# FFN gate and product one block later; mixer, prologue and seam reordered

## The chip, the cores and the metric

The kernel is one program that runs on the 8 cores of one Trainium2 chip. Each core computes one of the 8 prompt rows (2048 tokens) and 16 of the 128 sample sequences (8 tokens each). The metric is the device time of the slowest core in microseconds. Below it, all times are of one profiled execution unless said otherwise.

## The reference, cut to what matters

One layer: a token mixer of two head groups (HGRN2 and retention), then a gated feed-forward net (FFN) with a causal convolution of width 3 over positions, both added to the residual, then a last norm. Prompt rows start from zero state, sample sequences from given states.

```python
h = rmsnorm(x, w_norm1); proj = h @ w_in            # 1024 -> 4096: qa fa ia ga qb kb vb gb
f = lb + (1 - lb) * sigmoid(fa)                     # HGRN2: S = diag(f) S + (1-f) i^T, o = S^T q
oa = rmsnorm_head(o) * silu(ga)
qr, kr = rope(qb), rope(kb) * 128 ** -0.5           # retention: S = gamma S + k v^T, o = S^T q
ob = groupnorm_head(o) * silu(gb)
x = x + concat(oa, ob) @ w_out
h = rmsnorm(x, w_norm2); up = h @ w_ffn_in          # 1024 -> 5632
c = conv_b + sum(ext[:, j:j + nt] * conv_w[j] for j in range(3))   # ext: last 2 rows carried, then up
u, g = split(c); x = x + (silu(g) * u) @ w_ffn_out  # 2816 -> 1024
y = rmsnorm(x, w_norm_f)
```

The outputs are y for prompt and samples, and the new recurrent and convolution states.

## The kernel before, in words

A core has 17 tiles of 128 tokens: tile 0 of the order is the sample tile (its number is 16), the others are prompt tiles 0 to 15. There is no scheduler. Five programs are written out by hand, one for each engine (`sync` on SP, which only issues transfers; `pool` on POOL; `tensor` on PE; `scalar` on ACT; `vector` on DVE), and each engine runs its program in order. They meet at semaphores: `e.wait_ge(p_act, n)` waits until POOL has finished n products. So the order of the work is the order of the calls in each of the five programs.

**Mixer.** A prologue handles steps 0 to 2, then a loop `for i in range(3, 17)` projects tile i, scans and reads out tile k = i-2 and finishes tile k-1. On PE a step has, among others, the projections `Pf`, `Pq` (L880), `Prq`, `Prk`, `Pva`, `Pvb`, `Pgb`, `Pga` (L888), the scores `Psc` (L1003), the state update `Pu` (L1031), the readout `Po` (L1016, L1018), the transposition of the keys `PkT` (L957), the output projection `Py` (L1066), and for the sample tile, spread over the steps as units u, the readout `so` and the outer products `su` (L1099), which `uadd` on DVE (L1804) adds to the sample state. On ACT `onx` (L1382) normalises the readout with the factors that `mvp` on POOL makes (L644 to L660). POOL's step is `esc` (L675, scales a sample state), `rsx` (L614), `rs2` (L621), `rp`, `Sdec`, `mvp`. `Sadd` (L1736) adds the state update on DVE.

**FFN.** Four stages s of 512 prompt tokens. A stage has 22 blocks c; a block has two feature tiles of 128, numbered f = 44s + 2c (even: the gate g) and f + 1 (odd: u). For each, PE does 8 matmuls 128x512 (L1233) into one of four PSUM banks, ACT evicts it with the convolution's last tap to one of four buffers `cc[f % 4]` (L1562) and copies the last two columns aside (carry, L1567), DVE adds the two other taps (L1915, L1918), and in stages 1 to 3 POOL adds what the stage before left for the first two columns (L804; it counts `p_cv`). Then ACT makes `sgl`, the silu of the gate (L1532), and POOL the product `actT` (L823; it counts `p_act`). The even eviction of block c waits for the silu of block c-2, the odd one for the product of block c-2, as these free `cc[f % 4]`. In two of three blocks of stages 1 to 3 a feature tile of the sample tokens goes along (L1248, L1581, L1927, L828). In stage 0, `tail(c)` does what the mixer has left of tiles 14 to 16. After the 22 blocks comes the down projection `Pdn` (L1208) with the weight `Wfo`, tile by tile: 22 matmuls into each of two halves, and the first 22 wait one by one for the products. DVE adds the residual (L1946), ACT squares (L1601), POOL makes the last norm's factor (L751), DVE scales (`yx`, L1900).

```python
if f >= 4:                                   # ACT, ahead of the eviction L1562
    g = f - 4
    if g % 2: e.wait_ge(p_act, g // 2 + 1)
    else:     e.wait_ge(a_sgl, g // 2 + 1)
```

**Loads.** `load_win(m)` brings eight pieces of `w_in` (issued on POOL), L681 `Wout` (POOL), `load_sin` the sample states (SP, L419), `load_wfi` pieces of the FFN's up weight into the places of `w_in` pieces that are done with (POOL), `load_wfo` the down weight (POOL, L578), `load_r` residual tiles for the down projection (SP), and `wnf` is the last norm's weight (SP).

Of the kernel before, what the change touches and what calls it, by code (L numbers as in the profile page):

```python
# [10 lines left out]
ALU = mybir.AluOpType  # L11
# [37 lines left out]
def build_program():  # L49
# [306 lines left out]
    with contextlib.ExitStack() as stack:  # L356
# [49 lines left out]
        def sync(e):  # L406
# [108 lines left out]
            def load_r(r):  # L515
# [49 lines left out]
        def pool(e):  # L565
# [5 lines left out]

            def load_wfi(m):

                e.dma_start(out=Wfi[:, 2 * m:2 * m + 2].rearrange("p c k a f -> p c (k a f)"),
                            in_=w_fi_d[:, 2 * m + 2:2 * m + 4], max_dma_last_dim=8192).then_inc(l_wfi[m + 1], 16)

# [101 lines left out]
            rp(0)  # L678
            e.wait_ge(l_win[GB], 16)
            for hf in range(2):  # L680
                e.dma_start(out=Wout[:, hf].rearrange("p k n -> p (k n)"), in_=w_out_d[:, hf * 4096:(hf + 1) * 4096],  # L681
                            max_dma_last_dim=8192).then_inc(l_wout[hf], 16)
            rp(2)
            rsx(3)
            mvp(0)
            Sdec(1)
            esc(0)
            for i in range(3, 17):
                k, k1 = i - 2, i - 3
                for u in units(i - 1):  # L690
                    esc(u)
                if i == 16:
                    e.wait_ge(t_f, 17)
                    load_wfi(FA)
                if i + 1 <= 16:
                    rsx(i + 1)
                if k1 >= 0:
                    rs2(k1)
                if i == 16:
                    e.wait_ge(t_q, 17)  # L700
                    load_wfi(QA)
                    load_wfi(RQ)
                    load_wfi(RK)
                rp(i)
                if k + 1 < 16:
                    Sdec(k + 1)
                mvp(k)
                if i == 4:
                    e.wait_ge(d_q32, 1)
                    e.wait_ge(t_o, 2)  # L710
                    e.dma_start(out=W01[:].rearrange("p c k a f -> p c (k a f)"), in_=w_fi_d[:, 0:2], max_dma_last_dim=8192
                                ).then_inc(l_wfi[0], 16)
                if i == 16:
                    for m, t in ((VA, t_va), (VB, t_vb), (GA, t_ga), (GB, t_gb)):
                        e.wait_ge(t, 17)
                        load_wfi(m)

# [53 lines left out]
            def older(g):  # L771
# [14 lines left out]
                e.tensor_tensor(out=h0, in0=h0, in1=HS1[:], op=ALU.add).then_inc(p_hs, 1)  # L786

            for s in range(4):
                if s == 0:
# [4 lines left out]
                for c in range(22):  # L794
# [10 lines left out]

                    j = f // 2
                    e.wait_ge(a_sgl, j + 1)
                    if s > 0:
                        e.wait_ge(p_cv, f - 43)
                    else:  # L810
                        e.wait_ge(d_cv, f + 1)
                    if f == 1:

                        e.wait_ge(t_gb, 17)
                        e.wait_ge(t_qk, n_qk(16))
                        e.wait_ge(t_us, 32)
                        e.wait_ge(d_kT, 17)
                    if f == 39:
                        e.wait_ge(o_sin[0], 16 * n_sin(0))
                        e.wait_ge(o_sin[1], 16 * n_sin(1))  # L820
                    if c == 0 and s > 0:
                        e.wait_ge(t_dn, 2 * sum(len(DOWN[x]) for x in range(s)))
                    e.tensor_tensor(out=actT[:, c, :], in0=cc[f % 4][:], in1=sgl[j % 2][:], op=ALU.mult).then_inc(p_act, 1)  # L823
                    if q >= 0:
# [23 lines left out]
        def tensor(e):  # L848
# [281 lines left out]
            Pgb(0)  # L1130
            Pgb(1)
            so(0)
            su(0, 1)
            Pgb(2)
            so(1)
            su(1, 2)
            Pqk(2)
            T1(3)
            PkT(2)
            for i in range(3, 17):  # L1140
# [69 lines left out]
            for s in range(4):  # L1210
                if s > 0:
                    e.wait_ge(l_h2, 16 * s)
                for c in range(22):
# [5 lines left out]
                    for part in (1, 0):  # L1219
# [11 lines left out]
                        for k in range(8):  # L1231
                            w = W01[:, c, k, part, :] if c < 2 else Wfi[:, c - 2, k, part, :]
                            ins = e.matmul(bank(f % 4), lhsT=w, rhs=h2T[:, :, k, :], start=k == 0, stop=k == 7)  # L1233
                        ins.then_inc(t_up, 1)
                    q = sample_ft(s, c)
                    if q >= 0:
# [9 lines left out]
                        for k in range(8):  # L1246
                            w = W01[:, cS, k, pS, :] if cS < 2 else Wfi[:, cS - 2, k, pS, :]
                            ins = e.matmul(quarter(bk, 0), lhsT=w, rhs=h2S[:, k, :], start=k == 0, stop=k == 7)  # L1248
# [38 lines left out]
        def scalar(e):  # L1287
# [159 lines left out]
            vbx(2)  # L1447
            gax(0)
            gax(1)
            gax(2)  # L1450
            cast(0)
            gbx(0)
            gbx(1)
            sqx(3)
            sox(0)
            cast(1)
            xnx(3)
            gbx(2)
            sox(1)
            qkx(2)  # L1460
            ktx(2)
            onx(0)
            cast(2)
            for i in range(3, 17):
# [77 lines left out]
            for s in range(4):  # L1542
# [6 lines left out]
                for c in range(22):  # L1549
                    for part in (1, 0):  # L1550
# [57 lines left out]
        def vector(e):  # L1608
# [225 lines left out]
            Sadd(0)  # L1834
            stats(0)
            uadd(0)
            uadd(1)
            hTx(3)
            upre(2)
# [210 lines left out]
```

## Time and profile before

| what | value |
|---|---|
| median of 3 runs | 948.85 us (948.46 to 950.84) |
| the profiled execution's own time | 952.32 us |
| its span (core 6, the slowest; cores 943.0 to 950.6) | 950.6 us |
| PE busy | 881.3 us, 93% |
| DVE, ACT, POOL busy | 66%, 53%, 40% |
| granted clock, mean of core 6 | 0.989 |

The profile shows one execution. Its engines' busy shares are of the whole span, while the kernel has three quite different parts: the mixer with its prologue up to about 421 us, then four FFN stages, each followed by its down projection. PE starts the blocks of the stages at 421.10, 561.75, 687.82 and 810.94 us and the down projections at 517.73, 650.05, 773.17 and 896.34 us. So the rows are read part by part: the windows give the busy time of each engine in one stage, the timeline the order of instructions in it with the idle time ahead of each and what ended that, and the view of waits sums such idle times by pairs of lines.

### The profile page before, as it was taken

The numbers are of one execution on the slowest core, as the hardware profiler recorded it, in microseconds if no ns is written. First come the engines' busy times: TensorE is split into PE (matmuls) and PEld (weight loads), VectorE is DVE, ScalarE is ACT, GpSimd is POOL, SyncE is SP. The second block draws the span as 40 slices with busy tenths as digits, with TensorE's granted clock in tenths as the row PEclk, the third lists the DMA queues.
The fourth block names the chain that finished last, engine by engine and source line by source line (L and its number), as shares of the span: only waits on it lengthen the run. The fifth ranks groups of instructions, "written<-read, shape, count | busy, mean of one in ns | idle before, by whom it ended". The sixth has DMA issues, their size and how long they took to land.

```text
span 950.6 us, 20209 instructions; the slowest of 8 cores (943.0 to 950.6 us)
## 1 busy us (share of the span) xinstructions
PE 881.3 (93%) x5939; PEld 476.1 (50%) x5992; DVE 627.3 (66%) x1089; ACT 505.0 (53%) x1139; POOL 375.8 (40%) x728
## 2 busy tenths in 40 slices
PE   3987899999999999998999899999999999999997
PEld 2654566556656555554444344444444444444443
DVE  1856566767676767677777248885288872788822
ACT  3335666666676766657665125664166641566511
POOL 5015455555444444464543124443044430344401
PEclk9998999999999999999999899999999999999999
DMA  8998343222332233279999431001220011300012
GB/s 178 166 179 161 109 121 112 94 105 106 105 105 105 105 105 105 92 154 163 189 198 191 121 119 51 7 7 46 88 95 7 7 51 68 113 10 4 6 45 110
DMA packets 33208, 92.83 MB, mean 98 GB/s; under 512 B 3536, under 2 KB 9936, under 8 KB 33104
## 3 DMA queue, kind: packets, MB, share of 16 engines
q1 hardware_dynamic: 25776, 63.77, 19.5%
q0 software_dynamic: 7328, 27.79, 18.5%
q8 instruction: 52, 0.85, 0.4%
q14 instruction: 52, 0.43, 0.2%
HBM read 88.68 MB, written 30.65 MB: 126 GB/s over the span
## 4 chain that ended last, share of the span: by engine, by line
PE 41%; DVE 17%; issue 12%; ACT 12%; DMA 10%; POOL 5%; ACTq 1%; DVEq 1%; POOLq 0%; SPq 0%
PE ps L1208 16%; PE ps L888 10%; PE ps L1233 8%; DMA RA_win<-w_in 5%; DVE cc L1915 5%; DVE cc L1918 4%; ACT cc L1562 3%; ACT og L1384 2%; DVE Pc L1654 2%; DVE G L1644 2%; DVE S L1736 2%; PE ps L1066 1%; DMA Wfo<-w_fo 1%; ACT og L1382 1%; ACT ccS L1581 1%
## 5 line engine op out<-in xcount | busy, mean ns | idle before, releaser
L1233 PE MATMUL ps<-h2T,RA_wfi 128*128 128x512 bf16 x1280 | 287.3, 379 | 7.1 <-DVE cc L1918 7.1
L1233 PEld LDWEIGHTS ps<-h2T,RA_wfi 128*128 128x128 bf16 x1280 | 121.7, 98 | 152.1 <-issue 14.9
L888 PE MATMUL ps<-RA_win,hT 128*128 128x512 bf16 x783 | 182.5, 383 | 5.6 <-DMA RA_win<-w_in 3.7
L1208 PE MATMUL ps<-Wfo,actT 128*128 128x512 bf16 x688 | 154.0, 384 | 4.3 <-DMA Wfo<-w_fo 3.3
L1915 DVE SCALAR_TENSOR_TENSOR cc<-ps,convw,cc 128x511 f32<-128x511 f32 x176 | 131.2, 745 | 32.3 <-ACT carry L1567 30.4
L1918 DVE SCALAR_TENSOR_TENSOR cc<-ps,convw,cc 128x510 f32<-128x510 f32 x176 | 131.8, 749 | 19.0 <-DVE cc L1915 0.9
L1562 ACT ACTIVATE cc<-ps,convw 128x512 f32<-128x512 f32 x176 | 132.9, 778 | 20.2 <-PE ps L1233 14.7
L823 POOL TENSOR_TENSOR actT<-cc,sgl 128x512 bf16<-128x512 f32 x88 | 103.0, 1172 | 57.2 <-DVE cc L1918 46.8
L888 PEld LDWEIGHTS ps<-RA_win,hT 128*128 128x128 bf16 x816 | 77.8, 99 | 87.6 <-issue 8.0
L1532 ACT ACTIVATE sgl<-cc 128x512 bf16<-128x512 f32 x88 | 55.4, 630 | 120.8 <-POOL cc L804 101.3
L1208 PEld LDWEIGHTS ps<-Wfo,actT 128*128 128x128 bf16 x704 | 69.5, 99 | 88.1 <-issue 7.3
L1946 DVE TENSOR_TENSOR X<-ps,X 128x512 f32<-128x512 f32 x34 | 23.2, 691 | 111.5 <-PE ps L1208 111.5
L1601 ACT ACTIVATE xj<-X 128x1024 bf16<-128x1024 f32 x16 | 16.9, 1057 | 125.8 <-DVE X L1946 125.8
L804 POOL TENSOR_TENSOR cc<-cc,hl 128x2 f32<-128x2 f32 x132 | 25.7, 195 | 131.3 <-DVE cc L1918 131.3
L1066 PE MATMUL ps<-RA_wout,ogT 128*128 128x512 bf16 x269 | 62.7, 386 | 2.6 <-DMA RA_wout<-w_out 2.4
L1729 DVE TENSOR_TENSOR scm<-ps,cbf 128x1024 bf16<-128x1024 f32 x16 | 19.6, 1224 | 62.5 <-PE ps L1003 62.5
L751 POOL TENSOR_SCALAR st<-st 128x1 f32<-128x1 f32 x16 | 3.0, 190 | 126.1 <-ACT xj L1601 126.1
L1066 PEld LDWEIGHTS ps<-RA_wout,ogT 128*128 128x128 bf16 x272 | 26.7, 99 | 36.5 <-issue 7.6
L869 PE MATMUL ps<-hT,RA_win 128*128 128x128 bf16 x544 | 35.1, 227 | 2.4 <-DVE hT L1615 1.5
L614 POOL TENSOR_SCALAR st<-st 128x1 f32<-128x1 f32 x14 | 2.8, 197 | 84.6 <-ACT xn L1294 84.6
L869 PEld LDWEIGHTS ps<-hT,RA_win 128*128 128x128 bf16 x544 | 33.2, 102 | 2.8 <-issue 2.8
L621 POOL TENSOR_SCALAR st<-st 128x1 f32<-128x1 f32 x17 | 4.8, 282 | 72.3 <-ACT xn L1401 72.1
(186 smaller groups left out, 1359.9 us busy)
## 6 DMA issues: line engine op xcount, KB each, us to landing
RA_wfi<-w_fi POOLq DMA_DIRECT2D x10, 1024.0 KB, 19.8
X<-x SPq DMA_DIRECT2D x18, 512.0 KB, 3.9
x1s<-X SPq DMA_DIRECT2D x17, 512.0 KB, 3.1
X<-x1s SPq DMA_DIRECT2D x17, 512.0 KB, 3.2
RA_win<-w_in POOLq DMA_DIRECT2D x8, 1024.0 KB, 26.3
Sin<-ss SPq DMA_DIRECT2D x16, 512.0 KB, 5.1
nss<-Sin SPq DMA_DIRECT2D x16, 512.0 KB, 3.5
y<-X SPq DMA_DIRECT2D x16, 512.0 KB, 2.6
```

Source lines behind the costliest of these rows:

```text
L804: e.tensor_tensor(out=cv[:, 0:2], in0=cv[:, 0:2], in1=hl[:, gft, :], op=ALU.add).then_inc(p_cv, 1)
L823: e.tensor_tensor(out=actT[:, c, :], in0=cc[f % 4][:], in1=sgl[j % 2][:], op=ALU.mult).then_inc(p_act, 1)
L869: ins = e.matmul(quarter(fbank(i), h), lhsT=Win[:, FA, k, h * 128:(h + 1) * 128], rhs=hT[i % 3][:, k, :], start=k == 0, stop=k == 7)
L888: ins = e.matmul(bank(bk), lhsT=hT[i % 3][:, k, :], rhs=Win[:, m, k, :], start=k == 0, stop=k == 7)
L1066: ins = e.matmul(bank(ybank(k) + hf), lhsT=ogT[:, j, :], rhs=Wout[:, hf, j, :], start=j == 0, stop=j == 7)
L1208: return e.matmul(bank(dbank(nd)), lhsT=lhs, rhs=Wfo[:, c, hf * 512:(hf + 1) * 512], start=c == 0, stop=c == 21)
L1233: ins = e.matmul(bank(f % 4), lhsT=w, rhs=h2T[:, :, k, :], start=k == 0, stop=k == 7)
L1532: e.activation(out=sgl[j % 2][:], in_=cc[f % 4][:], func=AF.Silu).then_inc(a_sgl, 1)
L1562: e.activation(out=cv[:], in_=up, func=AF.Identity, scale=convw[:, 88 + gft:89 + gft], bias=convw[:, 132 + gft:133 + gft]).then_inc(a_cv, 1)
L1915: k = own.mark(e.scalar_tensor_tensor(out=cv[:, 1:512], in0=up[:, 0:511], scalar=w1, in1=cv[:, 1:512], op0=ALU.mult, op1=ALU.add))
L1918: e.scalar_tensor_tensor(out=cv[:, 2:512], in0=up[:, 0:510], scalar=w0, in1=cv[:, 2:512], op0=ALU.mult, op1=ALU.add).then_inc(d_cv, 1)
L1946: e.tensor_tensor(out=Xh, in0=bank(dbank(nd)), in1=Xh, op=ALU.add).then_inc(d_dn, 1)
```

## The change

Four parts, all of them a different order of the same calls.

- **FFN.** ACT makes the silu of block c-1 between the even and the odd eviction of block c, and not that of block c after its odd one. POOL makes the product of block c-1 after block c's two carried adds, and not that of block c. After the loop of a stage, the last silu and the last product follow.
- **Mixer loop.** PE does the readout `Po(k)` ahead of the sample outer products `su(u, i)`, and `PkT` between the two gate projections; ACT copies the transposed keys (`ktx`) ahead of the second gate (`gax`).
- **Prologue.** PE: `T1(3)` ahead of `so(0)`, `PkT(2)` ahead of `Pqk(2)`; ACT: `sqx(3)`, `xnx(3)` and `ktx(2)` earlier; DVE: `hTx(3)` ahead of `uadd(0)`; POOL issues the two `Wout` loads right after its memsets with no wait for the last `w_in` piece, and does `rsx(3)` ahead of `rp(2)`; SP's second sample-state load waits for the last `w_in` piece.
- **Seam to the FFN.** The pieces of the up weight go to other places of `w_in` (`wreg`), in the order in which the mixer is done with them; SP loads the residual tiles after the last piece of `Wfo`, and `wnf` after them.

```diff
@@ pool, prologue
             e.memset(qz[1][:], 0.0).then_inc(p_init, 1)
+            for hf in range(2):
+                e.dma_start(out=Wout[:, hf]...).then_inc(l_wout[hf], 16)
...
             rp(0)
-            e.wait_ge(l_win[GB], 16)
-            for hf in range(2):
-                e.dma_start(out=Wout[:, hf]...).then_inc(l_wout[hf], 16)
+            rsx(3)
             rp(2)
-            rsx(3)
@@ pool, FFN
+            def product(s, c):
+                f = 44 * s + 2 * c + 1
+                j = f // 2
+                e.wait_ge(a_sgl, j + 1)
+                if s > 0:
+                    e.wait_ge(p_cv, f - 43)
+                else:
+                    e.wait_ge(d_cv, f + 1)
...
+                e.tensor_tensor(out=actT[:, c, :], in0=cc[f % 4][:], in1=sgl[j % 2][:], op=ALU.mult).then_inc(p_act, 1)
...
-                    j = f // 2
-                    e.wait_ge(a_sgl, j + 1)
...
-                    e.tensor_tensor(out=actT[:, c, :], in0=cc[f % 4][:], in1=sgl[j % 2][:], op=ALU.mult).then_inc(p_act, 1)
+                    if c > 0:
+                        product(s, c - 1)
...
+                product(s, 21)
@@ tensor, mixer loop
                 Pq(i)
+                Po(k)
                 for u in units(i):
                     su(u, i)
-                Po(k)
...
                 Pgb(i)
+                PkT(i)
                 Pga(i)
-                PkT(i)
@@ scalar, FFN
-                        if f % 2 == 1:
-                            silu(f - 1)
+                        if part == 1 and c > 0:
+                            silu(f - 2)
...
+                silu(44 * s + 42)
@@ scalar, mixer loop
                 gbx(i)
+                ktx(i)
                 gax(i)
-                ktx(i)
@@ pool, seam
-                    for m, t in ((VA, t_va), (VB, t_vb), (GA, t_ga), (GB, t_gb)):
+                    for p, t in ((4, t_va), (5, t_vb), (6, t_gb), (7, t_ga)):
@@ sync
-            e.wait_ge(l_win[GA], 16)
+            e.wait_ge(l_win[GB], 16)
             load_sin(1)
-            e.wait_ge(l_win[GB], 16)
...
-            e.wait_ge(o_s, 16 * 8)
-            e.dma_start(out=wnf[:], in_=wnf_d).then_inc(l_wnf, 16)
...
+            e.wait_ge(l_wfo[4], 16)
             for r in range(3):
                 load_r(r)
+            e.wait_ge(o_s, 16 * 8)
+            e.dma_start(out=wnf[:], in_=wnf_d).then_inc(l_wnf, 16)
```

How the order of the instructions moves, at three places. POOL in the fourth FFN stage, blocks 4 and 5 (cc_92 and cc_93 are the even and odd buffer of block 4, cc_94 and cc_95 of block 5, sgl_96 and sgl_97 the two silu buffers), before:

```order
L804 TENSOR_TENSOR cc_92<-cc_92,hl_98 128x2 [waits d_cv]
L804 TENSOR_TENSOR cc_93<-cc_93,hl_98 128x2 [waits d_cv]
L823 TENSOR_TENSOR actT_90<-cc_93,sgl_96 128x512 [waits a_sgl,p_cv]
L828 TENSOR_TENSOR ccS_123<-ccS_123,HS_130 128x16x2 [waits p_hs,d_cvs]
L804 TENSOR_TENSOR cc_94<-cc_94,hl_98 128x2 [waits d_cv]
L804 TENSOR_TENSOR cc_95<-cc_95,hl_98 128x2 [waits d_cv]
L823 TENSOR_TENSOR actT_90<-cc_95,sgl_97 128x512 [waits a_sgl,p_cv]
```

and with the change:

```order
L832 TENSOR_TENSOR cc_92<-cc_92,hl_98 128x2 [waits d_cv]
L832 TENSOR_TENSOR cc_93<-cc_93,hl_98 128x2 [waits d_cv]
L814 TENSOR_TENSOR actT_90<-cc_95,sgl_97 128x512 [waits a_sgl,p_cv]
L840 TENSOR_TENSOR ccS_123<-ccS_123,HS_130 128x16x2 [waits p_hs,d_cvs]
L832 TENSOR_TENSOR cc_94<-cc_94,hl_98 128x2 [waits d_cv]
L832 TENSOR_TENSOR cc_95<-cc_95,hl_98 128x2 [waits d_cv]
L814 TENSOR_TENSOR actT_90<-cc_93,sgl_96 128x512 [waits a_sgl,p_cv]
```

Behind the two adds of block 4 there now stands the product of block 3 (cc_95, sgl_97), and that of block 4 (cc_93, sgl_96) stands behind both adds of block 5.

ACT in the same two blocks, before:

```order
L1562 ACTIVATE cc_92<-ps,convw_49 128x512 [waits t_up,a_sgl]
L1567 ACTIVATE carry_53<-ps 128x2
L1562 ACTIVATE cc_93<-ps,convw_49 128x512 [waits t_up,p_act]
L1567 ACTIVATE carry_53<-ps 128x2
L1532 ACTIVATE sgl_96<-cc_92 128x512 [waits p_cv,p_act]
L1581 ACTIVATE ccS_123<-ps,convw_49 128x128 [waits t_us2,a_sgs]
L1584 ACTIVATE scR_128<-ps 128x32 [waits p_hs]
L1562 ACTIVATE cc_94<-ps,convw_49 128x512 [waits t_up,a_sgl]
```

and with the change:

```order
L1575 ACTIVATE cc_92<-ps,convw_49 128x512 [waits t_up,a_sgl]
L1580 ACTIVATE carry_53<-ps 128x2
L1545 ACTIVATE sgl_97<-cc_94 128x512 [waits p_cv,p_act]
L1575 ACTIVATE cc_93<-ps,convw_49 128x512 [waits t_up,p_act]
L1580 ACTIVATE carry_53<-ps 128x2
L1594 ACTIVATE ccS_123<-ps,convw_49 128x128 [waits t_us2,a_sgs]
L1597 ACTIVATE scR_128<-ps 128x32 [waits p_hs]
L1575 ACTIVATE cc_94<-ps,convw_49 128x512 [waits t_up,a_sgl]
```

The silu between the evictions is that of the block before (sgl_97); no silu stands any more between the odd eviction of one block and the even one of the next.

PE in a step of the mixer loop, around the sample outer products (vblk, ktok_102), before:

```order
L880 MATMUL ps<-hT_72,RA_win 128x128 x31
L1099 MATMUL ps<-vblk_89,ktok_102 128x512 [waits d_vb,a_ktok,p_rp,d_S,d_us]
L1099 MATMUL ps<-vblk_89,ktok_102 128x512
L1016 MATMUL ps<-vv_103,scm_112 128x128 [waits d_scm,a_va,a_vb,p_Sb,d_x1]
L1018 MATMUL ps<-Sb_111,qkT_100 128x128
```

and with the change:

```order
L1029 MATMUL ps<-vv_103,scm_112 128x128
L1031 MATMUL ps<-Sb_111,qkT_100 128x128
L1112 MATMUL ps<-vblk_89,ktok_102 128x512 [waits d_vb,a_ktok,p_rp,d_S,d_us]
L1112 MATMUL ps<-vblk_89,ktok_102 128x512
L901 MATMUL ps<-RA_win,hT_72 128x512 [waits a_th,l_win4]
```

The outer products, which wait for `d_S` among others, now stand behind the sixteen matmuls of the readout and ahead of the next projection.

## Rows read from the trace of the kernel before

**Rows 1.** Waits of the whole span: total us, times, longest
```profile
ACT sgl L1532 <- POOL cc L804: 101.3, 66, 3.5
PE ps L1233 <- DVE cc L1918: 7.1, 17, 0.8
```

**Rows 2.** Windows, FFN stages 1 to 3: busy us per engine, granted clock, DMA share
```profile
core 6: us, PE busy (x) PEld busy (x) DVE busy (x) ACT busy (x) POOL busy (x), PEclk, DMA share, GB/s
561.75:650.05 88.30, 84.42 (x473) 40.90 (x473) 74.40 (x120) 51.80 (x140) 40.21 (x92) 1.00 0.08 30
687.82:773.17 85.35, 83.85 (x473) 41.01 (x473) 73.20 (x119) 51.76 (x139) 39.66 (x91) 1.00 0.10 32
810.94:896.34 85.40, 83.66 (x466) 40.45 (x465) 73.34 (x119) 51.76 (x139) 38.93 (x87) 1.00 0.09 30
```

**Rows 3.** Timeline, stage 1, two blocks: start, us, instruction, idle before and releaser
```profile
602.61 0.76 ACT L1562 ACTIVATE cc<-ps,convw 128x512 f32<-128x512 f32 x1
...
605.29 0.20 POOL L804 TENSOR_TENSOR cc<-cc,hl 128x2 f32<-128x2 f32 x1 [0.75 <-DVE cc L1918]
...
606.59 0.78 ACT L1562 ACTIVATE cc<-ps,convw 128x512 f32<-128x512 f32 x1
...
606.80 0.19 POOL L804 TENSOR_TENSOR cc<-cc,hl 128x2 f32<-128x2 f32 x1 [1.31 <-DVE cc L1918]
607.13 1.16 POOL L823 TENSOR_TENSOR actT<-cc,sgl 128x512 bf16<-128x512 f32 x1
```

**Rows 4.** Timeline, end of stage 0: POOL and ACT
```profile
517.04 0.81 POOL L578 DMA_DIRECT2D Wfo<-w_fo  x1 [7.21 <-DMA h2s<-h2st]
...
517.87 2.28 POOL L823 TENSOR_TENSOR actT<-cc,sgl 128x512 bf16<-128x512 f32 x2
519.14 0.78 ACT L1562 ACTIVATE cc<-ps,convw 128x512 f32<-128x512 f32 x1 [4.18 <-POOL actT L823]
```

**Rows 5.** Timeline, stage 2: the second block's odd eviction, and DVE's last norm
```profile
695.49 0.78 ACT L1562 ACTIVATE cc<-ps,convw 128x512 f32<-128x512 f32 x1 [0.74 <-PE ps L1233]
...
698.16 1.30 DVE L1900 SCALAR_TENSOR_TENSOR X<-X,st,wnf 128x1024 f32<-128x1024 f32 x1
```

**Rows 6.** Timeline, PE, first down projection
```profile
517.73 9.66 PE L1208 MATMUL ps<-Wfo,actT 128*128 128x512 bf16 x44
...
530.70 2.29 PE L1208 MATMUL ps<-Wfo,actT 128*128 128x512 bf16 x5 [3.31 <-DMA Wfo<-w_fo]
```

**Rows 7.** Windows, first down projection, after PE's longest wait in it
```profile
530.00:533.00 3.00, 2.29 (x5) 0.97 (x7) 0.69 (x1) 0.00 (x0) 0.00 (x0) 0.50 0.52 201
533.00:540.00 7.00, 6.79 (x25) 2.83 (x25) 1.39 (x2) 1.15 (x2) 0.74 (x2) 0.76 0.00 1
```

**Rows 8.** Timeline, two mixer steps: POOL's last operation of `mvp` and ACT's `onx`
```profile
256.26 1.15 ACT L1382 ACTIVATE og<-ps,mv 128x128 bf16<-128x128 f32 x4
...
279.75 0.20 POOL L660 TENSOR_TENSOR mv<-pw,mv 128x4 f32<-128x4 f32 x1
280.10 1.14 ACT L1382 ACTIVATE og<-ps,mv 128x128 bf16<-128x128 f32 x4
...
303.17 0.20 POOL L660 TENSOR_TENSOR mv<-pw,mv 128x4 f32<-128x4 f32 x1
...
303.78 1.16 ACT L1382 ACTIVATE og<-ps,mv 128x128 bf16<-128x128 f32 x4
```

**Rows 9.** Waits of the whole span: PE in the mixer
```profile
PE ps L1099 <- DVE S L1736: 6.9, 12, 0.8
...
PE ps L1003 <- issue: 5.1, 13, 0.4
```

**Rows 10.** Timeline, prologue: POOL's issue of `Wout`, PE, SP and ACT
```profile
67.87 1.46 POOL L681 DMA_DIRECT2D RA_wout<-w_out  x2 [19.13 <-DMA RA_win<-w_in]
...
92.80 3.47 PE L1066 MATMUL ps<-RA_wout,ogT 128*128 128x512 bf16 x8 [2.41 <-DMA RA_wout<-w_out]
...
98.09 1.06 ACT L1418 ACTIVATE Sinb<-Sin 128x1024 bf16<-128x1024 f32 x1 [8.76 <-DMA Sin<-ss]
```

More of the change, by code:

```diff
@@ L256, in nth, with wreg @@
         return {15: 17, 16: 16}.get(k, k + 1)
+    def wreg(p):
+        return (FA, RQ, RK, QA, VA, VB, GB, GA, 8, 9)[p]
     def xslot(k):
@@ L570, in load_win, with load_wfi @@
                             ).then_inc(l_win[m], 16)
-            def load_wfi(m):
+            def load_wfi(p):
+                m = wreg(p)
                 e.dma_start(out=Wfi[:, 2 * m:2 * m + 2].rearrange("p c k a f -> p c (k a f)"),
-                            in_=w_fi_d[:, 2 * m + 2:2 * m + 4], max_dma_last_dim=8192).then_inc(l_wfi[m + 1], 16)
+                            in_=w_fi_d[:, 2 * p + 2:2 * p + 4], max_dma_last_dim=8192).then_inc(l_wfi[p + 1], 16)
             def load_wfo(j, ca, cb):
@@ L610, in pool @@
             e.memset(qz[1][:], 0.0).then_inc(p_init, 1)
+            for hf in range(2):
+                e.dma_start(out=Wout[:, hf].rearrange("p k n -> p (k n)"), in_=w_out_d[:, hf * 4096:(hf + 1) * 4096],
+                            max_dma_last_dim=8192).then_inc(l_wout[hf], 16)
             def rsx(i):
@@ L678, in pool @@
             rp(0)
-            e.wait_ge(l_win[GB], 16)
-            for hf in range(2):
-                e.dma_start(out=Wout[:, hf].rearrange("p k n -> p (k n)"), in_=w_out_d[:, hf * 4096:(hf + 1) * 4096],
-                            max_dma_last_dim=8192).then_inc(l_wout[hf], 16)
+            rsx(3)
             rp(2)
-            rsx(3)
             mvp(0)
@@ L693, in pool @@
                     e.wait_ge(t_f, 17)
-                    load_wfi(FA)
+                    load_wfi(0)
                 if i + 1 <= 16:
@@ L699, in pool @@
                 if i == 16:
+                    e.wait_ge(t_rk, 17)
+                    load_wfi(1)
+                    load_wfi(2)
                     e.wait_ge(t_q, 17)
-                    load_wfi(QA)
-                    load_wfi(RQ)
-                    load_wfi(RK)
+                    load_wfi(3)
                 rp(i)
@@ L713, in pool @@
                 if i == 16:
-                    for m, t in ((VA, t_va), (VB, t_vb), (GA, t_ga), (GB, t_gb)):
+                    for p, t in ((4, t_va), (5, t_vb), (6, t_gb), (7, t_ga)):
                         e.wait_ge(t, 17)
-                        load_wfi(m)
+                        load_wfi(p)
             def tail(c):
@@ L786, in older @@
                 e.tensor_tensor(out=h0, in0=h0, in1=HS1[:], op=ALU.add).then_inc(p_hs, 1)
+            def product(s, c):
[6 more added lines that the diff above has]
+                    e.wait_ge(d_cv, f + 1)
+                if f == 1:
+                    e.wait_ge(t_ga, 17)
+                    e.wait_ge(t_qk, n_qk(16))
+                    e.wait_ge(t_us, 32)
+                    e.wait_ge(d_kT, 17)
+                if f == 39:
+                    e.wait_ge(o_sin[0], 16 * n_sin(0))
+                    e.wait_ge(o_sin[1], 16 * n_sin(1))
+                if c == 0 and s > 0:
+                    e.wait_ge(t_dn, 2 * sum(len(DOWN[x]) for x in range(s)))
+                e.tensor_tensor(out=actT[:, c, :], in0=cc[f % 4][:], in1=sgl[j % 2][:], op=ALU.mult).then_inc(p_act, 1)
             for s in range(4):
@@ L804, in pool @@
                             e.tensor_tensor(out=cv[:, 0:2], in0=cv[:, 0:2], in1=hl[:, gft, :], op=ALU.add).then_inc(p_cv, 1)
-                    j = f // 2
-                    e.wait_ge(a_sgl, j + 1)
[L808 to L822, printed above, removed]
-                    e.tensor_tensor(out=actT[:, c, :], in0=cc[f % 4][:], in1=sgl[j % 2][:], op=ALU.mult).then_inc(p_act, 1)
+                    if c > 0:
+                        product(s, c - 1)
                     if q >= 0:
@@ L1131, in tensor @@
             Pgb(1)
+            T1(3)
             so(0)
@@ L1136, in tensor @@
             su(1, 2)
+            PkT(2)
             Pqk(2)
-            T1(3)
-            PkT(2)
             for i in range(3, 17):
@@ L1231, in tensor @@
                         for k in range(8):
-                            w = W01[:, c, k, part, :] if c < 2 else Wfi[:, c - 2, k, part, :]
+                            w = W01[:, c, k, part, :] if c < 2 else Wfi[:, 2 * wreg(c // 2 - 1) + c % 2, k, part, :]
                             ins = e.matmul(bank(f % 4), lhsT=w, rhs=h2T[:, :, k, :], start=k == 0, stop=k == 7)
@@ L1246, in tensor @@
                         for k in range(8):
-                            w = W01[:, cS, k, pS, :] if cS < 2 else Wfi[:, cS - 2, k, pS, :]
+                            w = W01[:, cS, k, pS, :] if cS < 2 else Wfi[:, 2 * wreg(cS // 2 - 1) + cS % 2, k, pS, :]
                             ins = e.matmul(quarter(bk, 0), lhsT=w, rhs=h2S[:, k, :], start=k == 0, stop=k == 7)
@@ L1448, in scalar @@
             gax(0)
+            sqx(3)
             gax(1)
             gax(2)
+            xnx(3)
             cast(0)
@@ L1453, in scalar @@
             gbx(1)
-            sqx(3)
             sox(0)
             cast(1)
-            xnx(3)
             gbx(2)
             sox(1)
+            ktx(2)
             qkx(2)
-            ktx(2)
             onx(0)
@@ L1835, in vector @@
             stats(0)
+            hTx(3)
             uadd(0)
             uadd(1)
-            hTx(3)
             upre(2)
```

## The prediction

> **What bounds the kernel now.** I read the windows of the FFN stages first, then the waits summed over the span, then the order of instructions inside two blocks, and last the places that the change touches in mixer and prologue.
>
> PE is busy 84.42 of 88.30 us, 83.85 of 85.35 and 83.66 of 85.40 in stages 1 to 3 [rows 2]. So PE nearly bounds a stage: 22 blocks of some 3.83 us of PE, while a block takes 88.30/22 = 4.01 in stage 1 and 3.88 in stages 2 and 3. What stretches it is seen in the waits: ACT's silu waits 101.3 us for POOL's carried add, in all 66 blocks of these stages, and PE waits for DVE to free a bank, 7.1 us in 17 times [rows 1]. It is one loop per block: even eviction, DVE's taps, carried add, silu, next even eviction; two such evictions stand 606.59 - 602.61 = 3.98 us apart [rows 3]. The change takes this loop away: most of what there is to win is 7.1 us (3.88 + 1.50 + 1.74, span less PE's busy time) [rows 2].
>
> In the mixer two steps from one `onx` to the next take 23.84 and 23.68 us. `onx` starts 0.15 us after POOL's last `mvp` operation in the one (279.75 + 0.20 to 280.10), and 0.41 us after it in the other [rows 8]. So POOL's chain ends there last or 0.26 us ahead of the last.
>
> **FFN, the loop that replaces the old one.** The odd eviction of block c+1 waits for the product of block c-1, as before. Only now this product stands on POOL behind the carried add of block c's odd tile, and that needs DVE's taps on block c's odd tile, which need its eviction. So from one odd eviction to the next there is a new loop of a single block; before, the product of c-1 had come a block earlier and the same wait spanned two blocks. Its length: eviction to carried add 605.29 - 602.61 = 2.68 us (an even tile's; the odd tile goes through the same lines, and by then DVE is done with the even tile's taps, since these run while ACT waits for the product), the add 0.20, the product 1.16 [rows 3], and product's end to ACT's start 0.13 (517.87 + half of 2.28, to 519.14) [rows 4]. Sum **4.17 us**. If the product starts after the add as late as today (606.80 to 607.13, thus 0.13 more [rows 3]) it is 4.30. I take 4.17, since today's product waits for that very add, and the moved one for an add of the block before. Either is over today's 3.88 to 4.01. In stage 0 there are no adds, so the loop isn't there.
>
> The stage's length: in stage 2 the second block's odd eviction comes at 695.49 - 687.82 = 7.67 us after the start. From there 20 turns x 4.17 = 83.4 bring the last one to 91.1, and DVE's 1.30-us last norm [rows 5] falls into the loop; DVE has 4.17 - 73.20/22 = 0.84 us to spare per block, so it delays by 0.5: 91.6. PE may run two banks ahead and starts the down projection about 4 us before, does 20 matmuls at 9.66/44 = 0.22 us [rows 6] up to 92.0, and waits for the last product but one, which ends 2.68 + 0.20 + 1.16 = 4.04 after the eviction: 95.6. So PE waits **about 3.6 us**. The 24 matmuls left of the first tile take 5.3: 100.9. Today it is 85.35 + 9.66 = 95.0 in stage 2, 95.1 in stage 3 and 98.0 in stage 1. So +5.9, +5.8 and +2.9: **+14.6 us**. With 4.30 it is 60 x 0.13 = 7.8 more; at 4.02, as much shorter as the one row is longer, 9 less. Those are the ends.
>
> **The clock at the stages' ends.** Today PE waits 3.31 us once in the first down projection [rows 6]. After it the granted clock is 0.50 over 2.29 us of work and 0.76 over 6.79 [rows 7], so 2.29 x 0.5 + 6.79 x 0.24 = 2.8 us are lost, the lower level being 1.2 GHz and the full one 2.4. Three new waits of about 3.6 us cost nothing to 3 x 2.8 = 8.4. I take **+6**: the wait is of the size of the one shown, but it may come in two pieces, for the products of the last two blocks.
>
> Within the stages PE would wait 4.17 - 3.83 = 0.34 us per block. Today's 17 waits for a bank, up to 0.8 us long [rows 1], left the granted clock at 1.00 in all three windows [rows 2], so I add nothing. The Trainium skill speaks against that ("TensorE: Matmul & The Clock Gate", section "A second HAM failure mode: psum-queue depth-cycling"): there, a kernel that cycles through PSUM banks with short idle spells between groups of matmuls lost throughput to a clock that went back and forth. By the trace the sum stays, by the rule it grows by the third rival's price.
>
> **Mixer loop.** `su` waits 6.9 us for `Sadd` in 12 steps [rows 9]; moved behind the readout, that wait is covered by sixteen matmuls. `PkT` and `ktx` earlier let the scores follow sooner. But POOL's chain comes next at once: the mean of the two gaps over it, (0 + 0.26)/2 = 0.13 us, times 12 steps gives **-1.6**. If POOL's chain itself moves up, since DVE's and ACT's inputs to it come earlier, the end is 6.9 + 5.1 = 12 us, both of PE's waits [rows 9]; the other end is 0.
>
> **Prologue.** `Wout` is issued at 67.87 after POOL had waited 19.13 us, and PE waits 2.41 us for it at 92.80 and then takes 3.47 us for 8 matmuls [rows 10], at 0.22 each 1.8: 1.7 lost at the lower clock. Issued earlier, both go: **-4.1**. The other end is ACT's wait of 8.76 us for sample states [rows 10], which must come through the same DMA engines; POOL's scaling of them is no longer behind its wait, so that -8.8 is possible, and 0, if `Wout` only takes the place of other loads. The later SP load, the reorders of `hTx`, `T1`, `sqx` and `xnx` feed step 3, and what they bring is in this end.
>
> **Seam.** In stage 0 POOL's tail work now stands behind the product of the block before. At the end POOL waited 7.21 us for the stored activations before it could issue a piece of `Wfo`; the two products behind that came late, and ACT's eviction waited 4.18 us [rows 4]. PE paid 3.31 us for the `Wfo` piece [rows 6] and 2.8 for the clock. If the issue comes a block earlier, up to 6.1 is won; but POOL's hold then falls on a product which an earlier eviction waits for, which may cost what is not hidden of its 4.18: I allow 1.5. I take **-2.5**. The pieces of the up weight are costed at nothing: they stay behind the same POOL work, and PE has no wait for them. The loads of residual tiles and `wnf` are needed after the first tile's down projection only; were they late, the first `X` add would show it.
>
> **Sum.** 14.6 + 6 - 1.6 - 4.1 - 2.5 = +12.4. The profiled execution's own time is 952.3, 0.4% above the median of 948.85; its span is 950.6. So 964.7 against that execution, and **961.3 us** on the median.
>
> **Rivals.**
>
> - *PE becomes the bound (other side).* If the new loop takes less than 3.80 us (83.66/22), because the odd eviction's wait is met in time, the stages shrink to PE's busy time: -7.1, and with -8.2 of mixer, prologue and seam 948.85 - 15.3 = **933.5**. For it: the old loop is gone for certain. Against it: 2.68 + 0.20 + 1.16 are three row values on one chain with no slack in it.
> - *The mixer gives its waits back in full.* -12 in place of -1.6 and -8.8 in place of -4.1 with the FFN as forecast: 961.3 - 10.4 - 4.7 = **946.2**. For it: the waits are there [rows 9]. Against it: `onx` follows POOL [rows 8].
> - *The clock goes back and forth within the stages.* If one wait in three of 66 blocks drops it, 22 x (2.8 less the 1.0 us that three blocks have to spare) = 40: **1001**. Against it: clock 1.00 through today's waits. The page cited above is its source.
> - *The new loop, but no clock loss:* **955.3**, a part of the forecast's case.
> - *The change does not do what it says:* if POOL's loads of the up weight still stand behind its other work, the new places win nothing; costed so above.
>
> **Chances.** The forecast's mechanism (loop over 4.0) 0.71, PE bound 0.11, mixer in full 0.10, clock within stages 0.04, smaller mishaps 0.04. About 0.3%, 2.8 us, can be told from no change: faster is below 946.0, slower above 951.7. Faster: PE bound, and half of the mixer's case: 0.16. Same: the other half, and the forecast with its terms at their low ends: 0.11. Slower: 0.73. The range reaches from the mixer's case, 946, to the forecast with the 4.30-us loop and the full clock loss (7.8 + 2.4), rounded up by the seam's 1.5: 973. It leaves out PE bound, the clock's case and a little more.
>
> **What would show it.** Right: odd evictions in stages 1 to 3 wait for `actT` about 0.4 us or more in nearly every block and stand 4.1 to 4.3 us apart; silu's 101.3 us of waiting for the carried add are gone; stages 1 to 3 take 3 to 6 us more to the end of their first down-projected tile; PE waits over 3 us for a product at each end, with a lower clock behind. Wrong: blocks at 3.8 us, or a mixer step well under 23.6 us.

## The result, and the profile after

The changed kernel takes 967.11 us, the median of 4 runs (965.83 to 968.73); the kernel before, on the same chip, 949.65 (948.46 to 950.84). The ratio is 1.0185, 95% interval [1.0163, 1.0207]: slower by 17.5 us. Forecast were 961.3 us, slower by 12.4, with a range of 946 to 973. Below, a difference to the kernel before is taken from the ratio, which leaves out executions in which the cores of a die show a lower granted clock and a longer time. The profiled execution took 967.47 us of its own, with a span of 965.9 on core 6.

Where the time is, by the starts of PE's first block of each stage and of the down projections, in the two profiles:

| part | before, us | after, us | difference |
|---|---|---|---|
| up to stage 0 | 421.10 | 414.55 | -6.55 |
| stage 0 and its down projection | 96.63 + 44.02 | 103.02 + 38.67 | +6.39 - 5.35 |
| stage 1 and its down projection | 88.30 + 37.77 | 88.41 + 42.51 | +0.11 + 4.74 |
| stage 2 and its down projection | 85.35 + 37.77 | 87.88 + 42.56 | +2.53 + 4.79 |
| stage 3 to the end | 85.40 + 54.26 | 87.55 + 60.75 | +2.15 + 6.49 |

The sum is +15.3; the last three lines alone are +20.8. The table is of core 6, the slowest in both. The first two lines differ from core to core: by the median of the eight cores stage 0 starts at 417.97 before and 413.76 after (-4.2), takes 96.56 and 100.07 (+3.5), and its down projection 42.92 and 38.75 (-4.2).

The waits of the whole span (total us, times, longest) show the trade. The silu's 101.3 us for the carried add [rows 1] are gone but for 1.1, and in their place stands the odd eviction's wait for the product. Of the 62 waits in the first line, two are in stage 0; the other 60 fall in the 66 blocks of stages 1 to 3 and make 98.7 us:

```profile
ACT cc L1575 <- POOL actT L814: 107.9, 62, 6.7
...
ACT og L1395 <- POOL mv L669: 11.2, 12, 1.4
...
PE ps L1246 <- DVE cc L1932: 9.9, 17, 4.3
PE ps L1221 <- POOL actT L814: 9.4, 3, 3.5
```

The timeline of one block of stage 2 (start, us, instruction, idle before it and what ended that):

```profile
716.32 0.78 ACT L1575 ACTIVATE cc<-ps,convw 128x512 f32<-128x512 f32 x1 [1.58 <-POOL actT L814]
...
717.27 0.75 DVE L1929 SCALAR_TENSOR_TENSOR cc<-ps,convw,cc 128x511 f32<-128x511 f32 x1 [0.33 <-ACT carry L1580]
...
719.01 0.20 POOL L832 TENSOR_TENSOR cc<-cc,hl 128x2 f32<-128x2 f32 x1 [1.74 <-DVE cc L1932]
...
719.17 1.16 POOL L814 TENSOR_TENSOR actT<-cc,sgl 128x512 bf16<-128x512 f32 x1
...
720.42 0.78 ACT L1575 ACTIVATE cc<-ps,convw 128x512 f32<-128x512 f32 x1 [1.58 <-POOL actT L814]
```

Here is the new loop, link by link: from the odd eviction to the carried add 2.69 us, 0.16 to the product's start, 1.16 the product, 0.09 to the next odd eviction. That is 4.10; forecast were 2.68 + 0.20 + 1.16 + 0.13 = 4.17.

The same stages in the view of windows (as [rows 2]): PE takes longer for the same work, and the clock stays at 1.00.

```profile
556.24:644.65 88.41, 85.77 (x474) 39.85 (x473) 72.58 (x120) 52.68 (x142) 38.44 (x91) 1.00 0.08 30
687.16:775.04 87.88, 85.78 (x473) 39.82 (x473) 71.36 (x119) 52.00 (x140) 37.98 (x90) 1.00 0.09 31
817.60:905.15 87.55, 85.43 (x465) 39.39 (x465) 71.91 (x118) 51.76 (x138) 37.11 (x86) 1.00 0.09 29
```

At the stages' ends PE does some 20 matmuls and waits for the product. The timeline of PE at the three places:

```profile
644.65 4.26 PE L1221 MATMUL ps<-Wfo,actT 128*128 128x512 bf16 x19
651.81 8.32 PE L1221 MATMUL ps<-Wfo,actT 128*128 128x512 bf16 x30 [2.90 <-POOL actT L814]
...
782.32 8.03 PE L1221 MATMUL ps<-Wfo,actT 128*128 128x512 bf16 x29 [3.02 <-POOL actT L814]
...
912.88 8.22 PE L1221 MATMUL ps<-Wfo,actT 128*128 128x512 bf16 x24 [3.46 <-POOL actT L814]
```

and the windows behind these waits, with the granted clock in the third column from the right:

```profile
651.80:660.10 8.30, 8.29 (x30) 3.42 (x32) 1.29 (x2) 0.00 (x0) 1.18 (x2) 0.79 0.00 0
782.30:790.40 8.10, 8.08 (x30) 3.34 (x31) 1.23 (x2) 0.00 (x0) 1.19 (x2) 0.80 0.01 2
912.90:921.00 8.10, 8.10 (x25) 3.09 (x26) 0.01 (x1) 0.00 (x0) 0.94 (x1) 0.64 0.00 0
```

At 0.22 us each, 30, 29 and 24 matmuls would take 6.6, 6.4 and 5.3 us; they took 8.32, 8.03 and 8.22. So 1.7 + 1.6 + 2.9 = 6.2 us went to the clock and 9.4 to the waits. Together that is nearly the whole of what the last three down projections lost, 16.0.

Stage 0 lost 6.39 us. Its end in the timeline of POOL, ACT and PE, the counterpart of [rows 4]:

```profile
508.98 0.81 POOL L583 DMA_DIRECT2D Wfo<-w_fo  x1 [12.92 <-DMA h2s<-h2st]
509.81 2.28 POOL L814 TENSOR_TENSOR actT<-cc,sgl 128x512 bf16<-128x512 f32 x2
511.08 0.78 ACT L1575 ACTIVATE cc<-ps,convw 128x512 f32<-128x512 f32 x1 [6.71 <-POOL actT L814]
...
513.77 3.57 PE L1246 MATMUL ps<-h2T,RA_wfi 128*128 128x512 bf16 x8 [4.26 <-DVE cc L1932]
517.57 38.84 PE L1221 MATMUL ps<-Wfo,actT 128*128 128x512 bf16 x172 [0.22 <-issue]
```

POOL now waits 12.92 us for the stored activations (7.21 before), ACT behind it 6.71 (4.18 before), and, unlike before, PE behind that: 4.26 us, and then 8 matmuls that take 3.57 us, 1.8 more than at 0.22 us each (granted clock 0.50). In exchange PE has no wait for `Wfo` in the first down projection (last line; before, [rows 6]).

In the mixer, `onx` (as [rows 8]) now waits for POOL:

```profile
275.07 1.14 ACT L1395 ACTIVATE og<-ps,mv 128x128 bf16<-128x128 f32 x4 [1.23 <-POOL mv L669]
...
298.50 1.14 ACT L1395 ACTIVATE og<-ps,mv 128x128 bf16<-128x128 f32 x4 [0.78 <-POOL mv L669]
```

In the prologue PE has no wait for `Wout` any more, but its two waits for ACT's casts of the sample states grow from 0.53 and 2.08 us to 6.00 and 1.30. Behind the 6.00 the granted clock is 0.50 from 79.9 to 82.8 and 0.56 from there to 86.3 (PE's timeline; the 32 matmuls 128x128 of the second line took 1.95 us before):

```profile
79.96 0.27 PE L1096 MATMUL ps<-vv,scmS 128*128 128x128 bf16 x1 [6.00 <-ACT Sinb L1431]
...
82.83 3.42 PE L882 MATMUL ps<-hT,RA_win 128*128 128x128 bf16 x32
```

### The profile page after: what moved, and what is told of

It is laid out like the page before. It is cut to its first block, busy times and chain, and to the rows that moved or that the text cites. A ratio compares the mean times of both kernels' runs of the same rounds, so it can differ in the third digit from the quotient of the medians.

```text
span 965.9 us, 20196 instructions; the slowest of 8 cores (957.2 to 965.9 us)
## 1 busy us (share of the span) xinstructions
PE 887.4 (92%) x5926; PEld 472.5 (49%) x5992; DVE 618.6 (64%) x1089; ACT 506.6 (52%) x1139; POOL 373.2 (39%) x728
## 4 chain that ended last, share of the span: by engine, by line
PE 27%; DVE 19%; POOL 18%; issue 14%; DMA 11%; ACT 9%; DVEq 1%; POOLq 1%; ACTq 1%; SPq 0%
PE ps L1221 16%; POOL actT L814 6%; DVE cc L1929 6%; PE ps L1246 5%; DMA RA_win<-w_in 5%; DVE cc L1932 5%; DMA h2s<-h2st 4%; POOL S L675 2%; ACT og L1397 2%; POOL mv L667 2%; PE ps L901 2%; DVE Pc L1668 2%; DVE G L1658 2%; ACT og L1395 2%; POOL qtok L641 1%
## 5 line engine op out<-in xcount | busy, mean ns | idle before, releaser
L1246 PE MATMUL ps<-h2T,RA_wfi 128*128 128x512 bf16 x1280 | 295.8, 380 | 13.2 <-DVE cc L1932 9.9
L1575 ACT ACTIVATE cc<-ps,convw 128x512 f32<-128x512 f32 x176 | 137.5, 782 | 142.6 <-POOL actT L814 107.9
L1246 PEld LDWEIGHTS ps<-h2T,RA_wfi 128*128 128x128 bf16 x1280 | 118.8, 98 | 167.9 <-issue 43.3
L1221 PE MATMUL ps<-Wfo,actT 128*128 128x512 bf16 x688 | 158.8, 391 | 10.4 <-POOL actT L814 9.4
L901 PEld LDWEIGHTS ps<-RA_win,hT 128*128 128x128 bf16 x816 | 75.8, 98 | 87.6 <-issue 9.8
L757 POOL TENSOR_SCALAR st<-st 128x1 f32<-128x1 f32 x16 | 3.0, 190 | 137.0 <-ACT xj L1615 137.0
L623 POOL TENSOR_SCALAR st<-st 128x1 f32<-128x1 f32 x14 | 2.8, 197 | 102.2 <-ACT xn L1307 102.2
L1629 DVE TENSOR_TENSOR hT<-ps,small 128x1024 bf16<-128x1024 bf16 x17 | 20.8, 1224 | 22.2 <-PE ps L872 22.1
```

The source lines that it names most:

```text
L901: ins = e.matmul(bank(bk), lhsT=hT[i % 3][:, k, :], rhs=Win[:, m, k, :], start=k == 0, stop=k == 7)
L1221: return e.matmul(bank(dbank(nd)), lhsT=lhs, rhs=Wfo[:, c, hf * 512:(hf + 1) * 512], start=c == 0, stop=c == 21)
L1575: e.activation(out=cv[:], in_=up, func=AF.Identity, scale=convw[:, 88 + gft:89 + gft], bias=convw[:, 132 + gft:133 + gft]).then_inc(a_cv, 1)
```

## The experiments

All do the same work in another order. Ratios are to the kernel before, on the same chip, with 95% intervals.

**One part of the change at a time.** `e1_ffn_alone` is the kernel before with the FFN's silu and product moved; `e2_all_but_ffn` is the changed kernel with these two where they were:

```diff
-                    if c > 0:
-                        product(s, c - 1)
+                    product(s, c)
...
-                        if part == 1 and c > 0:
-                            silu(f - 2)
+                        if f % 2 == 1:
+                            silu(f - 1)
```

> The kernel before with the FFN part of the change alone (silu and product one block later). Theory (new one-block loop of 4.17 us and PE's wait for the last product but one): stages 1 to 3 and their down projections 20 to 21 us longer together than in the kernel before, odd evictions waiting for the product in nearly all of their blocks, and in stage 0 the hold by POOL's late weight load one block earlier in PE's order; 970 to 975 us in all, 1.022 to 1.027 of the kernel before. Rival (the FFN order costs little, and the loss comes from the reordered loads and mixer): within 5 us of the kernel before.

Measured: 971.29 us, ratio 1.0243 [1.0228, 1.0257], +23.0 us. As the theory had it; in its profile ACT waits for the product in 60 of the 66 blocks of stages 1 to 3, 98.8 us in all, and PE 9.4 us in 3 down projections. At the end of stage 0 PE waits ahead of its last 8 matmuls, and then goes through the first down projection with no wait for `Wfo`, though SP's loads are where they were:

```profile
516.92 3.57 PE L1240 MATMUL ps<-h2T,RA_wfi 128*128 128x512 bf16 x8 [5.02 <-DVE cc L1926]
520.28 38.93 PE L1215 MATMUL ps<-Wfo,actT 128*128 128x512 bf16 x176
```

The rival falls: the FFN's order alone loses more than the whole change does.

> The whole change but the FFN part (silu and product where they were). Theory: mixer and prologue keep their 6.5 us, stages 1 to 3 are as before, and stage 0 too: 943 us, 0.993 of the kernel before. Rival (the reordered loads of the seam cost stage 0 its 6.4 us): stage 0 near 103 us and no gain, 949 to 950.

Measured: 939.63 us, ratio 0.991 [0.9896, 0.9923], 8.5 us less than before: more than expected. Stage 0 takes 96.4 us, as before, and the first down projection 38.0 in place of 44.0: the wait for `Wfo` is gone. So the rest of the change wins, and the seam has a share in it.

**Where the FFN's loss lies.** `e3_product_first` moves the product ahead of the two adds and leaves the late silu:

```diff
+                    if s > 0 and c > 0:
+                        product(s, c - 1)
                     for part in (1, 0):
...
-                    if c > 0:
+                    if s == 0 and c > 0:
                         product(s, c - 1)
```

> The changed kernel, with one thing moved: in stages 1 to 3 POOL makes the product of block c-1 ahead of block c's two carried adds, not behind them; the late silu stays. Theory (the wait is for the adds that stand ahead of the product): the odd eviction no longer waits, a block takes PE's 3.83 us, stages 1 to 3 take 84 to 85 us and PE doesn't wait 3 us in the down projection; 967 less 20.8 less up to 7: 939 to 947 us. Rival (the late silu between the evictions is what delays): blocks stay over 4.0 us, 960 to 967.

Measured: 936.13 us, ratio 0.9869 [0.9849, 0.9888], below the expected 939. Its windows of stages 1 to 3 (same columns):

```profile
556.14:638.82 82.68, 82.68 (x474) 41.15 (x473) 73.45 (x123) 55.85 (x145) 40.22 (x94) 1.00 0.09 32
676.80:759.48 82.68, 82.68 (x474) 41.14 (x473) 73.55 (x124) 55.88 (x145) 40.81 (x94) 1.00 0.10 33
797.46:879.69 82.23, 82.23 (x465) 40.71 (x464) 73.38 (x123) 55.63 (x144) 39.41 (x90) 1.00 0.09 32
```

PE is busy for the whole of each stage. One product moved past two adds of 0.2 us makes 31.0 us by the medians, 30 by the ratios. The late silu, which e3 keeps, is harmless; the loop was closed by the product's place. That the late silu is what takes the old loop away fits, but no run moves it alone.

**The wait at the stages' ends.** `e4_down_split20` leaves the FFN as changed and only lets PE do 20 and not 21 matmuls of either half ahead of the rest:

```diff
-                    for c0_, c1_ in ((0, 21), (21, 22)):
+                    for c0_, c1_ in ((0, 20), (20, 22)):
```

> The changed kernel, with PE's order in the first down-projected tile of stages 1 to 3 split at block 20 and not 21: 20 matmuls into each half ahead of the last two of each, so that 4.4 us of work cover the wait for the last product but one. Theory (waits of 2.9 to 3.5 us and the clock lost behind them are 9.4 + 6.3 us of the loss): stages 1 to 3 keep their 88 us, the down projections return to about 37.8, 967 less 15.7: 951 to 952 us. Rival (the clock falls for the slow blocks and not for this wait): only the waits go, 957 to 958. Rival (the wait moves to the last product): 963 to 967.

Measured: 951.39 us, ratio 1.0032 [1.002, 1.0044], 15.7 us below the changed kernel's 967.1 by the medians and 14.5 by the ratios, as the theory said. PE goes through the down projection with no wait (its timeline):

```profile
643.01 38.15 PE L1221 MATMUL ps<-Wfo,actT 128*128 128x512 bf16 x176
681.00 1.24 PE L1246 MATMUL ps<-h2T,W 128*128 128x512 bf16 x5
```

while stages 1 to 3 keep 88.22, 87.70 and 87.40 us. So the clock fell for that wait and not for the slow blocks, and nothing moved on to the last product.

**The hold in stage 0.** `e5_first_tail18` is e3 with POOL's last `Wfo` load one block later:

```diff
-                elif c == 17:
+                elif c == 18:
                     e.wait_ge(t_xn2, 17)
                     e.wait_ge(o_h2, 16 * 12)
```

> The kernel of e3_product_first with one more thing moved: POOL's last load of the down weight, with its waits, stands one block later in stage 0 (tail of block 18, not 17), so that what is queued behind it is the product that was queued there in the kernel before. Theory (that hold, a block early, makes PE wait 4.3 to 5.0 us in stage 0 and do 8 matmuls at the lower clock): the wait goes, stage 0 takes 96 to 97 us, 936 less 5 to 6: 930 to 931 us. Rival (the load is then late for the down projection): stage 0 gains, the first down projection waits 3 us and loses 3 to the clock, 936.

Measured: 928.93 us, ratio 0.979 [0.9777, 0.9803], 7.2 us less than e3 and better than the expected 930 to 931. PE's wait is down from 4.54 to 2.24 us, at full clock, and the load is not late. First e3, then e5, PE's timeline at the end of stage 0:

```profile
513.51 3.57 PE L1248 MATMUL ps<-h2T,RA_wfi 128*128 128x512 bf16 x8 [4.54 <-DVE cc L1934]
516.88 39.43 PE L1223 MATMUL ps<-Wfo,actT 128*128 128x512 bf16 x176
```

```profile
500.42 10.52 PE L1248 MATMUL ps<-h2T,RA_wfi 128*128 128x512 bf16 x48 [2.24 <-DVE cc L1934]
510.99 37.94 PE L1223 MATMUL ps<-Wfo,actT 128*128 128x512 bf16 x172
```

**Prologue and mixer by themselves.** `e6_prologue_alone` and `e7_mixer_alone` put one of these parts into the kernel before:

```diff
 e6:
+            for hf in range(2):
+                e.dma_start(out=Wout[:, hf]...).then_inc(l_wout[hf], 16)
...
-            e.wait_ge(l_win[GB], 16)
-            for hf in range(2):
-                e.dma_start(out=Wout[:, hf]...).then_inc(l_wout[hf], 16)
...
 e7:
+                Po(k)
                 for u in units(i):
                     su(u, i)
-                Po(k)
```

> The kernel before with the prologue part alone (early output-weight loads, the reorders of steps 0 to 3, second state load a weight later). Theory (the PE wait for the output weight and its lower clock go): the first steady step's normalisation 3 us earlier, the rest as before: 945 to 947 us, 0.995 to 0.998. Rival (all of the 6.5 us ahead of the FFN is the prologue's): 942 to 943.

Measured: 948.44 us, ratio 0.9993 [0.9984, 1.0003], 0.7 us less and not told from no change. Less than the expected 945 to 947. Its first steady `onx` starts at 109.12, 3.2 us earlier than in the profile before (112.34), but only 1.9 earlier than in that of e1 (111.03), which has the old prologue too.

> The kernel before with the mixer loop's part alone (readout ahead of the outer products, keys between the gates). Theory (POOL's chain to the normalisation comes next): 0.25 us per step for 12 steps and 0.5 at the end, 945 to 946.5 us, with the normalisation waiting for POOL in each step. Rival (no wait takes their place): 12 us less, 937.

Measured: 947.91 us, ratio 0.9983 [0.9974, 0.9993], 1.6 us less, which falls short of the expected 945 to 946.5. By its profile 12 steps take 284.8 us, 23.73 each. Before it is 23.92, with one step of 24.85 among them; e1 and e6, which have the old loop, come to 23.82 and 23.84. So a step gains 0.1 to 0.2 us. The rival falls: POOL's chain is next, as `onx` now waits for it 15 times, 15.7 us in all.

**The sample-state load.** `e8_first_tail18_sin_ga` is e5 with SP's second state load back on the earlier weight piece:

```diff
+            e.wait_ge(l_win[GA], 16)
+            load_sin(1)
             e.wait_ge(l_win[GB], 16)
-            load_sin(1)
             load_sin(2)
```

> The kernel of e5_first_tail18 with the second sample-state load back where it was (one weight piece earlier). Theory (the load a piece later makes ACT's cast and PE's sample readout wait 6 us, all of it on the path of step 3): 2 to 5 us less than e5_first_tail18. Rival (the prologue is bound by the sum of its transfers): within 1 us of e5_first_tail18.

Measured: 926.36 us, ratio 0.9764 [0.9752, 0.9777], 2.6 us less than e5, as the theory had it. If that move costs as much in e6, the rest of the prologue brings 0.7 + 2.6 = 3.3 us; no run has the rest alone.

**The seam.** `e9_seam_alone` is the kernel before with the seam's part, `e10_sp_order_alone` with nothing but SP's later loads of residual tiles and `wnf`:

```diff
+            e.wait_ge(l_wfo[4], 16)
             for r in range(3):
                 load_r(r)
```

> The kernel before with the seam's part alone (places and order of the up weight's pieces; residual tiles and last norm's weight loaded after the down weight). Theory (what is left of the 9.1 us of e2_all_but_ffn after 0.7 for the prologue alone and 1.6 for the mixer alone is the seam's: the 3.3 to 3.9 us wait for the down weight in the first down projection and the clock behind it): 6 to 7 us less than the kernel before, 943, ratio 0.993, with no such wait. Rival (the wait goes only because mixer and prologue are earlier too): 948 to 949.

Measured: 944.71 us, ratio 0.9953 [0.994, 0.9965], 4.5 us less; less than the expected 6 to 7, with the wait gone.

> The kernel before with two moves on SP alone: residual tiles after the last piece of the down weight, and the last norm's weight behind them. Theory (those four loads of 512 KB share the engines with the store that POOL waits for and with the down weight): all of the gain of e9_seam_alone, 943. Rival (the order of the up weight's pieces brings it): 949.

Measured: 944.23 us, ratio 0.996 [0.9936, 0.9985], the same within the intervals: SP's order brings the gain, and the new places of the up weight nothing that can be told. The view of transfers says how. Before, in the stretch around the load (KB each, us to landing):

```profile
X<-x1s SPq DMA_DIRECT2D x3, 512.0 KB, 20.5
...
Wfo<-w_fo POOLq DMA_DIRECT2D x1, 768.0 KB, 13.3
...
h2s<-h2st SPq DMA_DIRECT2D x1, 256.0 KB, 10.9
```

and in e10:

```profile
X<-x1s SPq DMA_DIRECT2D x3, 512.0 KB, 6.5
...
Wfo<-w_fo POOLq DMA_DIRECT2D x1, 768.0 KB, 7.7
...
h2s<-h2st SPq DMA_DIRECT2D x1, 256.0 KB, 9.1
```

The piece of `Wfo` lands 5.6 us sooner after its issue and the store that POOL waits for 1.8 sooner, when the loads that nobody needs yet don't stand ahead of them. That they share the DMA engines is the reading of these landing times; which of the four loads matters is not shown.

**One block more.** `e11_first_tail19_sin_ga` moves the load of e8 from the tail of block 18 to that of 19.

> The kernel of e8_first_tail18_sin_ga with POOL's last load of the down weight another block later (tail of block 19). Theory (PE waits 0.9 to 2.2 us less in stage 0, as the hold is over before the products that matter): 1 to 2 us less than e8_first_tail18_sin_ga, 924.5 to 925.5. Rival (the load is then late and the first down projection waits): 927 to 930.

Measured: 926.19 us, ratio 0.9757 [0.9743, 0.9771], the same as e8: neither the gain nor the loss that was expected. PE's wait for a bank at the end of stage 0, 0.94 us in e8, is gone, but the wait for a piece of the up weight is 1.91 in place of 0.39. e8 and e11 beat both kernels, by 22 to 23 us the one before and by 41 the changed one.

## Why the prediction came out as it did

- **The new loop** was right in its mechanism and nearly in size: 4.17 us forecast, 4.10 measured; stages and waits +14.6 forecast, 4.8 + 9.4 = 14.2 measured. e3 shows that the place of the product behind the adds makes it. (The lower end, 4.02, is 0.15 below 4.17 and not the 0.13 that its reason gives; nothing in the sum or the range rests on it.)
- **The clock at the stages' ends**: +6 forecast, 6.2 measured. e4 shows that the wait is its cause, since there the blocks are as slow and the clock stays.
- **The clock within the stages**: nothing forecast, 1.00 measured in all three windows, through 15 waits for a bank of 0.28 to 0.60 us. The Trainium skill ("TensorE: Matmul & The Clock Gate", section "A second HAM failure mode: psum-queue depth-cycling") tells of a kernel in which short idle spells between groups that cycle through banks made the clock go back and forth; this one's didn't.
- **What the old loop cost** was put too low: "most of what there is to win is 7.1 us". e3 got the three stages to 82.68, 82.68 and 82.23, 11.5 us less than before. PE's busy time, which the prediction took for PE's work, was too long a floor: 83.66 to 84.42 us before for as many matmuls, at the same clock of 1.00, as take 82.2 to 82.7 in e3. The rival on the other side, 933.5, comes near to e3's 936.1 by luck: the stages gave 11.5 for its 7.1, and the hold in stage 0, sized at 1.5 in its seam term, cost 7.2 (e5).
- **Mixer loop**: -1.6 forecast, -1.6 measured alone (e7, interval -0.7 to -2.5), and `onx` waiting for POOL in each step is the reason given.
- **Prologue**: the term -4.1 was too large; alone it brought 0.7. PE's wait for `Wout` did go, but "The later SP load" was put into the same end with no price of its own, and it makes PE wait 6.00 us for the sample states; e8 prices it at 2.6.
- **Seam**: this step failed. It was put as -2.5, from a `Wfo` issue that comes a block earlier, with 1.5 allowed for the hold of POOL. The -2.5 is a choice between 0 and 6.1 - 1.5 = 4.6, not a sum. In the two profiles stage 0 and its down projection came out at +1.0 on core 6, at -0.7 by the median of the cores. The hold, sized at 1.5, cost PE 4.26 us and 1.8 at the lower clock, and e5 gets 7.2 back; the 1.5 took it to be hidden, though it now hits the product of a block earlier while POOL's release comes only 1.5 us sooner from the stage's start (95.94 before, 94.43 after). The gain on the other side is there, and two things bring it, each without the other. In e1 the issue comes 2.4 us sooner from the stage's start (93.50), but PE also comes 5.0 us later to the down projection, by the hold itself. In e2, e9 and e10 it is the order of the loads on SP, which the prediction costed at nothing.
- **The sum.** 12.4 forecast, 17.5 measured, so 5.1 are missing. Of these 2.2 are in no part of the table: its two executions lie 15.2 us apart (967.47 - 952.32), as the one before was 2.7 above its median. In the table the FFN's terms make +20.8 for 20.6, the seam +1.0 for -2.5, and all that lies ahead of stage 0 -6.55 for -5.7; so the seam is the term that was off, by 3.5. That -6.55 comes near is partly luck, as the profile before was a late one there: in e1, which has the same code up to that point, stage 0 starts at 418.62 on the slowest core, not at 421.10. By the median of the cores it is -4.2, and alone prologue and mixer bring 0.7 + 1.6 = 2.3.
- **The parts alone** don't add up: e1's +23.0 and e2's -8.5 make +14.5, not 17.5. The late product and SP's order each take away the same wait for `Wfo`, which is so counted twice: the first down projection is 5 to 6 us shorter in either (44.02 before, 38.77 and 37.99). That is more than the 3.0 that are missing; the rest stays open.

## What to carry to other kernels

When a producer is put off by one round to shorten one loop, follow every wait on its result and count what now stands ahead of it on its engine: here two adds of 0.2 us ahead of a product turned a wait over two blocks into one over a single block, at a cost of 30 to 31 us against the same product ahead of them. A wait of 3 us in the first down-projected tile cost two thirds of itself again in clock, so filling it with 20 matmuls that are ready paid more than the wait. Loads that nobody waits for yet are best issued behind the ones that somebody does: here that won about 4 us.

## What the runs showed of the hardware that was not expected

Four loads of 512 KB on SP's queue, issued behind and not ahead of a load of 768 KB on POOL's, changed the landing of that load from 13.3 to 7.7 us (before and e10). After PE waits of 2.90 and 3.46 us the granted clock came out at 0.79 and 0.64 over the next 8 us: waits that differ by 0.6 us cost 1.7 and 2.9 us, which the runs here don't explain.
